# Moved waits in the front of a hybrid encoder layer: state memset, convolution pieces, PSUM banks, identity load

## What was changed

VectorE clears the scan's first state after it has made the scan's inputs, and GpSimd does one convolution triple ahead of the scan in place of two; the second is spread over levels 0 to 3, and the sums of squares of the four triples now stand in level 0 of each pair. The solved keys (`wt`) are written to banks 0 and 1 in place of 4 and 5. The eight output tiles rotate over banks 7, 0 and 1. The identity matrix is loaded by a DMA of its own behind the first tile of x, TensorE waits for each bank of the transposed x when it first needs it, and the orders of the last output tiles, transposes and logits are changed on TensorE, VectorE and ScalarE.

```diff
-        CONV_SUMS = {(0, 0): 0, (0, 2): 1, (2, 2): 2, (3, 2): 3}
+        CONV_SUMS = {(0, 0): 0, (1, 0): 1, (2, 0): 2, (3, 0): 3}
@@ bank plan
-            plan2("wt", cp, 4)
+            plan2("wt", cp, 0)
-        X2_BANK = {(0, 0): 7, (0, 1): 7, (1, 0): 0, (1, 1): 1, (2, 0): 7, (2, 1): 0, (3, 0): 1, (3, 1): 7}
-        H2_BANK = {0: 4, 1: 2, 2: 4, 3: 2}
+        X2_BANK = {(0, 0): 7, (0, 1): 0, (1, 0): 1, (1, 1): 7, (2, 0): 0, (2, 1): 1, (3, 0): 7, (3, 1): 0}
+        H2_BANK = {0: 2, 1: 4, 2: 2, 3: 4}
@@ sync: loads
                 sp.dma_start(xa[:, a, :], xv[:, a, :]).then_inc(ld_x[a], 16)
-            for dst, src in ((mats[:, 0:M_PACK, :], consts[:, 0:M_PACK, :]), (cm[:, :, :], masks), (pc[:, :], pcol), (iot[:, :], iota[:, 0:512]),
+                if a == 0:
+                    sp.dma_start(mats[:, 0:1, :], consts[:, 0:1, :]).then_inc(ld_id, 16)
+            for dst, src in ((pc[:, :], pcol), (mats[:, 1:M_PACK, :], consts[:, 1:M_PACK, :]), (cm[:, :, :], masks), (iot[:, :], iota[:, 0:512]),
                              (wup[:, 0, :], wa_up), (wup[:, 1, :], g_up), (brt, b_router)):
@@ gpsimd
-            for j in range(2):
-                pool.wait_ge(p_ready, N_CONV0 + 3 * (j + 1))
-                for piece in range(4):
-                    conv_piece(4 * j + piece)
-            pool.wait_ge(w_used[0], (NGP + 3) // 4)
-            pool.memset(state[0], 0.0)
-            pool.drain().then_inc(init_done, 1)
+            pool.wait_ge(p_ready, N_CONV0 + 3)
+            for piece in range(4):
+                conv_piece(piece)
             pool.wait_ge(cm_ready, 1)
-            CONV_AT = {7: (8,), 8: (9,), 9: (10,), 10: (11,), 13: (12,), 14: (13, 14), 15: (15,)}
-            NORM_AT = {3: 0, 5: 1, 16: 2}
+            CONV_AT = {0: (4,), 1: (5,), 2: (6,), 3: (7,), 6: (8,), 7: (9, 10), 8: (11,), 12: (12,), 13: (13, 14), 14: (15,)}
+            NORM_AT = {4: 0, 9: 1, 15: 2, 18: 3}
...
-            conv_norm(NJ - 1)
@@ scalar
             squares2(1)
             keep_rows(0)
+            keep_rows(1)
             squares2(2)
-            keep_rows(1)
             keep_rows(2)
@@ vector
             dve.drain().then_inc(cm_ready, 1)
+            dve.wait_ge(w_used[0], (NGP + 3) // 4)
+            nc.vector.memset(state[0], 0.0)
+            dve.drain().then_inc(init_done, 1)
...
             scan_centre(last_cp)
-            residual(1, 1)
             second_norm(0)
             scan_inverse(last_cp)
-            second_norm(1)
+            residual(1, 1)
             scan_unit(last_cp)
             scan_gate(last_cp)
+            h2_gain(0)
             residual(2, 0)
+            second_norm(1)
             residual(2, 1)
-            h2_gain(0)
             logits_bias(0)
+            h2_gain(1)
             second_norm(2)
             residual(3, 0)
-            h2_gain(1)
             logits_bias(1)
+            h2_gain(2)
             residual(3, 1)
-            h2_gain(2)
             logits_bias(2)
@@ tensor
-            pe.wait_ge(ld_par, 112)
+            pe.wait_ge(ld_id, 16)
             for a in range(NT):
...
-            for b in range(KD):
-                pe.wait_ge(free[b], 1)
+            pe.wait_ge(ld_par, 112)
...
                     for k in range(KD):
+                        if i == 0:
+                            pe.wait_ge(free[k], 1)
                         last = mm(bank(b), wbuf[g % 4][:, k, m0:m0 + P], hT[:, k, :], start=(k == 0), stop=(k == KD - 1))
...
             pe.wait_ge(y_ready, last_cp)
+            project(2, 0, 0, 4)
             scan_spread(last_cp)
-            project(2, 0, 0, KD)
-            project(2, 1, 0, KD)
+            project(2, 0, 4, KD)
...
             transpose_h2(0)
+            project(2, 1, 0, KD)
             logits(0)
             pe.wait_ge(y_ready, NCP)
-            project(3, 0, 0, KD)
+            project(3, 0, 0, 4)
             transpose_h2(1)
+            project(3, 0, 4, KD)
             logits(1)
-            project(3, 1, 0, KD)
-            for a in range(2, NT):
-                transpose_h2(a)
-                logits(a)
+            project(3, 1, 0, 4)
+            transpose_h2(2)
+            project(3, 1, 4, KD)
+            logits(2)
+            transpose_h2(3)
+            logits(3)
```

More of the change, by code:

```diff
@@ L194, in build @@
         ld_late = sem("late_w_in_loaded")
+        ld_id = sem("identity_loaded")
         w_used = [sem(f"w_in_used{b}") for b in range(4)]
```

## The computation

```python
h = rms_norm(x)
p = h @ w_in                                  # 1024 -> 3328 columns
y_conv = group_rms_norm(B * causal_dwconv3(C * u), conv_norm_g, 8)
y_rwkv = rwkv7_mixer(...)                     # 8 heads x 64, a scan over frames:
    sa    = einsum("bhvk,bhk->bhv", state, -kk_t)
    state = state * w_t + sa * (kk_t * a_t) + v_t * k_t
    out_t = einsum("bhvk,bhk->bhv", state, r_t)
x = x + concat(y_conv, y_rwkv) @ w_out
h = rms_norm(x)
x = x + moe(h)                                # softmax router, top 4 of 32,
    act = (clip(up) + 1) * (gate * sigmoid(1.702 * gate));  y = act @ w_down[e] + b_down[e]
out = rms_norm(x)
```

## The kernel as it stood

| what | value |
|---|---|
| profiled execution: its own time / span of the trace | 1562.08 / 1560.4 us |
| PE busy | 1394.9 us (89%) |
| DVE / ACT / POOL busy | 510.0 / 195.1 / 271.1 us |
| HBM read | 443.75 MB |
| 21 to 175 us (projections): PE busy, granted clock | 151.66 of 154 us, 1.00 |
| 175 to 188 us (before the scan): PE busy, granted clock | 0.19 of 13 us, 0.71 |
| 188 to 235 us (first pair): PE busy, granted clock | 39.05 of 47 us, 0.86 |
| 330 to 378 us (last pair): PE busy, granted clock | 38.51 of 48 us, 0.82 |
| 424 to 470 us (output tiles, logits): PE busy, granted clock | 39.53 of 46 us, 0.98 |
| 470 to 494 us (routing): PE busy, granted clock | 5.06 of 24 us, 0.58 |
| 600 to 700 us (experts): PE busy, DMA share | 100.00 of 100 us, 1.02 |

### One profiled run, no edit

How to read it: one execution, slowest core, us unless ns; L and a number is a source line. 1 busy time by engine, 2 the same in 40 slices (tenths; PEclk the granted TensorE clock), 3 DMA queues, 4 the chain that set the end, 5 groups by cost and what they waited for, 6 DMA issues and landing times.

```text
span 1560.4 us, 26595 instructions
## 1 busy us (share of the span) xinstructions
PE 1394.9 (89%) x9992; PEld 541.7 (35%) x9993; DVE 510.0 (33%) x1140; ACT 195.1 (13%) x353; POOL 271.1 (17%) x205
## 2 busy tenths in 40 slices
PE   6999689877884999999999999899999899999993
PEld 3444346564542223323323333232332232322320
DVE  2474054454446322322223222331232221332311
ACT  2412022221100000000001000000010000100012
POOL 0000624420411021112111121121111111111110
PEclk9999899977996999999999899999999999999996
DMA  8110000210627999999999999999999999999913
GB/s 325 54 61 21 0 2 3 92 75 2 222 109 312 399 407 409 415 415 413 407 412 380 391 407 416 412 414 408 415 414 416 414 408 414 415 410 396 387 62 124
DMA packets 75022, 454.80 MB, mean 291 GB/s; under 512 B 12670, under 2 KB 12670, under 8 KB 24048
## 3 DMA queue, kind: packets, MB, share of 16 engines
q1 hardware_dynamic: 63184, 432.90, 67.7%
q0 software_dynamic: 10624, 16.80, 4.5%
q10 hardware_dynamic: 1152, 4.19, 0.7%
HBM read 443.75 MB, written 16.84 MB: 295 GB/s over the span
## 4 chain that ended last, share of the span: by engine, by line
PE 73%; DMA 15%; DVE 4%; issue 3%; POOLq 1%; ACT 1%; DVEq 1%; POOL 1%; SPq 0%; ACTq 0%
PE psum L1850 21%; PE psum L1900 12%; DMA weight_ring<-in_w_gu 12%; PE psum L1480 9%; PE psum L1857 7%; PE psum L1908 4%; PE psum L1649 4%; DMA work_area<-h_scratch,rows_to_gather 3%; PE psum L1490 3%; PE psum L1510 1%; PE psum L1835 1%; PE psum L1874 1%; PE psum L1543 1%; PE psum L1530 1%; DVE weight_ring L857 1%
## 5 line engine op out<-in xcount | busy, mean ns | idle before, releaser
L1850 PE MATMUL psum<-weight_ring,work_area 128*64 128x512 f32 x2048 | 470.6, 606 | 29.1 <-DMA weight_ring<-in_w_gu 24.2
L1850 PEld LDWEIGHTS psum<-weight_ring,work_area 128*64 128x64 f32 x2048 | 139.4, 138 | 330.9 <-issue 281.4
L552 POOL DMA_INDIRECT sum_scratch<-work_area,rows_to_add x32 | 51.8, 1619 | 837.2 <-DVE conv_lagged L865 449.2
L861 DVE TENSOR_SCALAR work_area<-psum 128x512 f32<-128x512 f32 (+1 forms) x48 | 31.6, 685 | 501.4 <-PE psum L1874 257.7
L1480 PE MATMUL psum<-work_area,weight_ring 128*128 128x512 f32 x320 | 139.6, 594 | 4.1 <-DVE work_area L861 2.5
L1900 PE MATMUL psum<-weight_ring,work_area 128*64 128x512 f32 x512 | 123.1, 619 | 0.0
L1857 PE MATMUL psum<-weight_ring,work_area 128*32 128x512 f32 x1024 | 123.1, 598 | 0.0
L1900 PE MATMUL psum<-work_area 128*64 128x512 f32 x512 | 122.2, 615 | 0.0
L783 ACT ACTIVATE work_area<-psum 128x512 f32<-128x512 f32 x32 | 19.1, 597 | 624.7 <-PE psum L1874 326.8
L1480 PEld LDWEIGHTS psum<-work_area,weight_ring 128*128 128x128 f32 x320 | 60.1, 190 | 82.6 <-issue 82.6
L548 POOL DMA_INDIRECT work_area<-h_scratch,rows_to_gather x62 | 63.9, 1031 | 37.2 <-issue 18.6
(11 more groups left out here) (218 smaller groups left out, 1243.3 us busy)
## 6 DMA issues: line engine op xcount, KB each, us to landing
weight_ring<-in_w_gu SPq DMA_DIRECT2D x256, 1024.0 KB, 21.4
weight_ring<-in_w_down SPq DMA_DIRECT2D x64, 1024.0 KB, 20.6
work_area<-in_w_down SPq DMA_DIRECT2D x64, 1024.0 KB, 19.9
weight_ring<-in_w_in SPq DMA_DIRECT2D x13, 1024.0 KB, 8.8
work_area<-in_x SPq DMA_DIRECT2D x8, 512.0 KB, 10.3
weight_ring<-in_w_out SPq DMA_DIRECT2D x1, 4096.0 KB, 13.9
h_scratch<-work_area ACTq DMA_DIRECT2D x4, 512.0 KB, 5.6
sum_scratch<-work_area ACTq DMA_DIRECT2D x4, 512.0 KB, 6.4
```

What stands on the lines that cost most here:

```text
L552: pool.indirect_dma_start(dst, bass.IndirectOffsetOnAxis(ap=rows, axis=0), y, None, bounds_check=2 * T - 1, oob_is_err=False, compute_op=A ...
L861: return nc.vector.tensor_scalar(out, a, s1, None, op0)
L1850: last = mm(half(f, c), xi_a[:, k, :], wgu_sb[:, k, c0:c0 + 512], start=(k == 0), stop=False, skip_group_check=True)
```

## Timing with the edit

Change in run time: -3.8%.

The changed kernel takes 1497.69 us (median of 4 runs, 1496.7 to 1500.8), the kernel before 1558.49 us in the same session: a ratio of 0.9616, 95% interval 0.9583 to 0.965. It is 60.8 us faster; 31 to 32 us were forecast. The profiled execution took 1496.94 us, its span is 1495.1 us. The profiled execution of the kernel before took 1562.08 us, 3.6 us more than its median, so differences between the two profiles come out somewhat larger than 60.8 us.

What follows compares the result with a forecast made beforehand. It took TensorE's waits to bound the first 494 us and expert-weight DMA the rest. Savings of 13 + 8.5 + 4 + 4.5 + 6 = 36 us, less 4 us for returning waits, gave 1527 us, range 1517 to 1539.

Steps and rivals of the forecast that it cites:

- the four waits that it named: TensorE's waits before the scan (13.0 us), solved keys (11.5), last convolution normalisation (4.6) and spread product (4.3) go.
- 4 us won and 4 us lost: Scan: last convolution normalisation runs earlier, 4 us gained; waits returning on GpSimd's masks and VectorE's reciprocals, 4 us off.
- the output tiles: Output stage: half a projection fills 4.3 us before the spread product, splitting others fills gaps before the logits; 6 us.
- solved keys in banks 0 and 1: Scan: 11.5 us of waits for VectorE go, but ScalarE's copies hold those banks for the next level; 8.5 us.
- the head: Kernel start: transposes follow VectorE and end near 15.2 us, bank-by-bank waiting saves another 2 us; 4.5 us together.
- the state cleared by VectorE: Before the scan: VectorE, idle 37.7 us, clears the state in time; nearly all of the 13.0 us wait goes.
- GpSimd had room for the moved pieces: Scan: the convolution triple's four pieces move into levels of about 9 us, in which GpSimd has room.
- The expert stage kept its length: From 494 us on: DMA engines always busy with expert weights, so the stage keeps its length and starts earlier.
- The way to the other side: Masked products 2 us later in most levels, longer clock drop as experts start: near 1565 us; slower given 0.02.

## Looking back

### Why the prediction was too small by half

The prediction was 1527 us with a range of 1517 to 1539; the time is 1497.69 us. The direction was right, and the four waits that it named went. The size was not: the gain is 60.8 us where about 31 were forecast. The main cause of the larger gain is where the convolution's side work stands inside the scan. The prediction counted its new places as 4 us won and 4 us lost, and they gave 15.2 us. The two further misses are the output tiles, which were sized too small, and TensorE's clock, which stood in the sum at nothing. Three measured kernels between the one before and the one after, each with one part more, give the parts:

| part added | kernel takes, us | gain, us | forecast, us |
|---|---|---|---|
| none | 1558.5 | | |
| solved keys in banks 0 and 1 | 1547.5 | 11.0 | 8.5 |
| and the head and the output tiles | 1527.1 | 20.4 | 4.5 + 6 |
| and the new places of the convolution's sums, pieces and normalisations | 1511.8 | 15.2 | 4 - 4 |
| and the state cleared by VectorE, one triple ahead | 1497.7 | 14.2 | 13 |

The kernel of the fourth row was measured in another session, in which the kernel before took 1557.0 us in place of 1558.3 or 1558.5, so the last two gains are good to about 1.5 us.

**The main miss: the convolution's work in the scan.** The prediction counted 4 us for the last normalisation that runs earlier, and took 4 us off for "waits that come back on GpSimd's masks and VectorE's reciprocals, which now all fall in levels 1 and 2". That step had the sign wrong. Added last but one, the new places gave 15.2 us; added alone to the kernel before, they took it from 1557.0 to 1536.1 us, 20.9 us. In the chain of waits of the kernel before, six of the eight reciprocals of 1.75 us (10.5 us) stood on the path, five of them in levels 3 and 4. In level 4 of the first pair one of them came ahead of the next pair's first inverse and of the copy that frees banks 4 and 5. With the sums in level 0 of each pair the reciprocals fall in levels 1 and 2, and in the chains of the kernel after and of the kernel with the new places alone only two of the eight are left (3.5 us). The prediction read the reciprocals as work to be placed and did not look where they already stood. No run moves the reciprocals without the sums, pieces and normalisations that moved with them: that the new places gave the gain is measured, and that it came through the reciprocals is read from the chains and from where the waits shrank.

**One cause was priced in two places.** The 11.5 us for which the solved keys waited were priced as a matter of banks. With the new places alone and the old banks that wait measured 4.7 us; with everything changed but the banks, 4.4 us. So about 7 of the 11.5 us go with the new places as well as with the new banks, and 5.8 of them went in the two pairs where a reciprocal stood in front of the copy and the next pair's first inverse. The banks are worth 11 us in the kernel before and 6.8 us in the kernel after (1504.5 against 1497.7), so the two parts overlap. The forecast of 8.5 us lies between, for a reason that was half right.

**The clock was left out of the sum.** The scan ran at a granted clock of 0.85 before and 0.97 after. If every stretch is at one of the two levels, 1.2 or 2.4 GHz, that is about 66 us at half clock in the 220 us before (2 x 0.15 x 220) and about 11 us in the 181 us after, both estimates. The new banks alone raised the clock of the old kernel's scan to 0.94, and so did the new places alone. When 25 products that nobody reads filled five of the old kernel's waits, the granted clock of the scan rose from 0.85 to 0.97 and the scan took 206.5 us in place of 220.0, 13.5 us less with no wait removed. The Trainium skill, page "TensorE: Matmul & The Clock Gate", section "Part 1", says that "the default state is throttled, and activity releases the throttle", and this trace agrees. The Trainium skill, same page, section "Terms", prices the penalty as the throttled time times one minus the clock's share. By it the 54 us of half clock that the products took away (66 less 12, again estimates) come to an estimate of 27 us. The trace does not bear this size out: without the added products TensorE was busy for 15.9 us less, and the scan was 13.5 us shorter, which would fit if part of the half clock fell in time in which TensorE waited; no run separates this. The whole kernel with these products did not end measurably earlier (0.9985, interval 0.9964 to 1.0007), so a higher clock is shown to go with a shorter scan, and its share of the 60.8 us is not a measured number. One place shows the second price of a wait directly. In the kernel with only the solved keys' banks changed, the second output tile waited 2.3 us for bank 7, and its eight products then took 5.40 us at a clock of 0.68; in the kernel that has the new output banks as well they started without a wait and took 3.70 us at 1.00.

**How the scan's 38.7 us add up.** TensorE's idle time in the scan fell by 21.0 us, from 36.7 to 15.7, and its busy time by 17.7 us, from 183.3 to 165.6, with the same 3783 recorded products. Of the idle time 18.4 us are three waits: 11.5 for the keys, 4.6 for the last normalisation and 2.3 for a second output tile in bank 7. The reciprocals on the chain are part of TensorE's idle time already and are not added to it. The busy time is where the clock shows, and it rests on modelled ends of the products. In the kernel with the convolution's new places alone the same account gives 14.0 us less idle and 13.7 us less busy. So in both, nearly half of the time by which the scan became shorter is not idle time, and a sum of waits does not hold it.

**Head and output tiles: 20.4 us measured, 10.5 forecast.** The head was sized rightly, 4.9 us in the trace (first projection product at 15.84 in place of 20.73 us). From the last mean to the first expert product it was 8.4 us between the kernels before and after (85.5 to 77.0 us). The forecast missed the output work inside the last part of the scan: in the two measured kernels that differ in these two parts only, the stretch from the third mean to the last shrank from 27.8 to 23.7 us, 2.3 of it a wait of the second tile for bank 7, which the three banks remove, and 1.7 the tile's own products at full clock. The profiles of this pair differ by 22.8 us: 6.2 ahead of the scan, 4.0 in it, 6.9 behind it, and 5.7 in the expert stage (1072.2 against 1066.5 us), where nothing was changed. Of these 5.7 us, 4.5 are one idle stretch among the experts that the profile gives no releaser and that the other kernel of the pair does not have; its cause is open. So 15 to 17 us is the part of the 20.4 that has a place in the trace.

**What held.** VectorE cleared the state in time and the 13.0 us before the scan went: with the two triples and GpSimd's memset ahead of the scan put back, and nothing else, the kernel took 1511.8 us, 14.2 us more. GpSimd had room for the moved pieces: TensorE waited 2.7 us in all for its masked products, 3.3 us before. The expert stage kept its length, 1066.7 us before and 1066.1 us after, so all of the front's gain reached the end. The way to the other side, delayed masked products and a longer time at low clock when the experts start, did not come about: in the first 56 us of the expert stage the granted clock was 0.93 before and 0.94 after.

### What to carry to other kernels

- When work of a side branch is moved, look in the chain of waits for where it stands now, at each engine's queue and not only at the engine that waits: here a reciprocal of 1.75 us in front of a copy was counted as a wait for a PSUM bank. With six of the eight reciprocals in levels 3 and 4, six of the eight stood in the chain; with all of them in levels 1 and 2, two did.
- A wait of TensorE in a chain of small steps can have a second price, the work behind it at half clock: here 1.7 us behind a wait of 2.3 us. Read the granted clock of the stage beside its waits before the sum is made.
- Before a part is priced, ask whether two parts of the change shorten the same wait; add parts one after the other, and measure from both ends.

### What the runs showed of the hardware that was not expected

- Products that nobody reads raised the clock as much as removed waits did: in all 10 executions with the 25 unread products the mean granted clock was 0.961 to 0.971, against 0.947 to 0.956 without them.
- One wait of 13.0 us just ahead of the scan left the scan behind it at a clock of 0.96, beside 0.97 without the wait. The kernel before has the same wait ahead of its scan, and its scan, with waits of up to 4.6 us inside, ran at 0.85. So the low clock of that scan did not come from the long wait ahead of it.
- Ahead of the first expert product TensorE stood idle for 0.93 to 0.96 us in seven kernels and for 6.47 us in the one with the unread products, with no releaser in the profile. The kernel with only the solved keys' banks changed has an additional stretch of 4.53 us later among the experts. In the kernel with the unread products the longer stretch took back 5.5 of the 13.5 us that the scan had gained. Both are seen in one profiled execution. The cause is open.
